# Output projection: the first two token tiles go column chunk by column chunk together, and the relative-bias table is built first

## The edit

The rel/one-hot loads, the three matmuls and the store of the bias table move from behind `vg` to the top of the program, on the same engines. In the output projection tiles 0 and 1 are taken as a pair: 15 matmuls of chunk 1 for each, the `oc7` matmul of chunk 0 for each, then what is left of chunk 1, chunk 2, chunk 3, each for tile 0 and tile 1. The normalization of tile 0 comes after chunk 3 of tile 1, where it came after chunk 1 of tile 1.

```diff
+        S.dma("sp", [plain_dma(relx[0:32, :], d_rel.ap()),
+                     plain_dma(ohs[:, :, :], d_oh.ap().rearrange("p (r u) -> p r u", u=384))], "s_c6", writes=["relx", "ohs"])
+        S.op("dve", lambda e: e.memset(relx[32:33, :], -30000.0), writes=["relx32"])
+        S.op("dve", lambda e: e.tensor_copy(out=relrep[:, :, :], in_=relx[:, :].unsqueeze(1).broadcast_to([33, 16, 8])),
+             reads=["relx", "relx32"], writes=["relrep"])
+        for r in range(3):
+            b = nextbank()
+            S.op("pe", lambda e, b=b, r=r: e.matmul(psf[b][:, 0:384], lhsT=relrep[:, :, :].rearrange("p a h -> p (a h)"),
+                                                  rhs=ohs[:, r, :], start=True, stop=True),
+                 reads=["relrep", "ohs"], writes=[f"ps{b}"])
+            S.op("dve", lambda e, b=b, r=r: e.tensor_copy(out=gsb[:, r, :], in_=psf[b][:, 0:384]),
+                 reads=[f"ps{b}"], writes=["gsb"])
+        S.dma("sp", plain_dma(bass.AP(d_g, 0, [[3 * GROW, 8], [GROW, 3], [1, GROW]]), gsb[0:8, :, :]), "s_g",
+              reads=["gsb"], writes=["g"])
...
-        S.dma("sp", [plain_dma(relx[0:32, :], d_rel.ap()),
-                     plain_dma(ohs[:, :, :], d_oh.ap().rearrange("p (r u) -> p r u", u=384)),
-                     plain_dma(identf[:, :], d_ident.ap()),
+        S.dma("sp", [plain_dma(identf[:, :], d_ident.ap()),
                      plain_dma(validf[:, :], d_valid.ap())],
-              "s_c0", after=["ring3"], writes=["identf", "validf", "relx", "ohs"])
+              "s_c0", after=["ring3"], writes=["identf", "validf"])
...
-        def wo_mm(t):
+        def wo_parts(t):
...
-            gs = [c_group(c) for c in range(1, 4)]
-            if t == 0:
-                for g in gs:
-                    run_mms(g, 15)
-                c0_part()
-            else:
-                c0_part()
+            return c0_part, [c_group(c) for c in range(1, 4)]
+
+        def wo_mm(t):
+            c0_part, gs = wo_parts(t)
+            c0_part()
             run_mms(gs[0], 16)
-            if t >= 1:
-                ln1_B(t - 1)
+            ln1_B(t - 1)
             for g in gs[1:]:
                 run_mms(g, 16)
-            if t >= 2:
-                tr1_tile(t - 2)
+            tr1_tile(t - 2)
...
-        for t in range(8):
+        pair = [wo_parts(t) for t in range(2)]
+        for _, gs in pair:
+            run_mms(gs[0], 15)
+        for c0_part, _ in pair:
+            c0_part()
+        for c in range(3):
+            for t, (_, gs) in enumerate(pair):
+                run_mms(gs[c], 16)
+                if c == 2:
+                    ln1_A(t)
+        ln1_B(0)
+        for t in range(2, 8):
             wo_mm(t)
             ln1_A(t)
         ln1_B(7)
```

More of the change, by code:

```diff
@@ L445, in build_program @@
         S.op("dve", lambda e: e.memset(eps[:, :], LN_EPS), writes=["eps"])
-        S.op("dve", lambda e: e.memset(relx[32:33, :], -30000.0), writes=["relx32"])
         S.op("dve", lambda e: e.tensor_copy(out=identb[:, :], in_=identf[:, :]), reads=["identf"], writes=["identb"])
@@ L449, in build_program @@
              reads=["validf"], writes=["vones"])
-        S.op("dve", lambda e: e.tensor_copy(out=relrep[:, :, :], in_=relx[:, :].unsqueeze(1).broadcast_to([33, 16, 8])),
-             reads=["relx", "relx32"], writes=["relrep"])
         def load_xTh(tb):
@@ L484, in build_program @@
         run_all([vg_group(1, t) for t in range(8)])
[L485 to L493, removed]
         S.alias(["ohs", "relx", "relx32", "relrep", "gsb", "identf"], ["xTh0"])
```

## What the kernel has to compute

```python
bias = rel_bias[t5_bucket(jnp.maximum(steps, 0) * dilation)].transpose(2, 0, 1)
scores = scores + bias[None, :, None, None]          # 8 dilated heads, 3 patterns
...
mix = jnp.concatenate([o_dil, o_sg, o_mem], axis=-1) @ w_out[l]  # (B,S,2048) @ (2048,2048)
x = layer_norm(DEEPNORM_ALPHA * x + mix, ln1_g[l], ln1_b[l])
f = (jax.nn.silu(x @ w_gate[l]) * (x @ w_up[l])) @ w_down[l]
x = layer_norm(DEEPNORM_ALPHA * x + f, ln2_g[l], ln2_b[l])
```

## Where the time went without the edit

| What | Value |
|---|---|
| Time, median of 3 runs | 1659.28 us (1658.54 to 1661.97) |
| The profiled execution: time; span of its slowest core, 6 | 1660.26 us; 1658.4 us |
| Spans of cores 0 to 7 | 1656.6, 1644.7, 1656.0, 1635.7, 1635.6, 1655.1, 1658.4, 1636.4 us |
| TensorE busy | 1607.6 us, 97% of the span |
| VectorE busy from 660 to 680 us | 18.41 of 20 us |
| Granted TensorE clock, 600 to 640 and 640 to 660 us | 0.86 and 0.85 (1.00 before and after) |
| TensorE's wait for `woc`, cores 0, 2, 5, 6 | 12.5, 11.8, 10.5, 14.2 us |
| The same, core 7; cores 3 and 4 | 0.2 us; none listed |

### One profiled run, no edit

The page is one execution under the profiler, slowest core; times in us unless marked ns, Lnnn a source line. Parts: engine busy times, 40 slices in busy tenths (PEclk is TensorE's granted clock), DMA queues, the critical chain, the costliest instruction groups (busy, mean ns, idle before and its releaser), DMA issues.

```text
span 1658.4 us, 27518 instructions; the slowest of 8 cores (1635.6 to 1658.4 us)
## 1 busy us (share of the span) xinstructions
PE 1607.6 (97%) x11126; PEld 998.5 (60%) x11126; DVE 485.3 (29%) x737; ACT 274.1 (17%) x477; POOL 95.3 (6%) x135
## 2 busy tenths in 40 slices
PE   5999999999999996999999999999999999999997
PEld 2788877455555552444444444444444478888996
DVE  0063100166666673981111111111111101120248
ACT  0110111254444430341000000000000000000000
POOL 3100000000000000000010010000000000001000
PEclk9999999999999997999999999999999999999998
DMA  9999663225434897455466484444444254444443
GB/s 142 154 172 175 125 108 76 44 50 93 79 70 76 141 177 167 164 153 109 77 109 114 77 146 77 77 76 77 77 76 77 50 204 71 71 71 75 87 128 153
DMA packets 138470, 175.90 MB, mean 106 GB/s; under 512 B 54467, under 2 KB 85443, under 8 KB 136812
## 3 DMA queue, kind: packets, MB, share of 16 engines
q0 software_dynamic: 63024, 114.30, 43.1%
q1 hardware_dynamic: 75324, 59.85, 13.5%
HBM read 265.31 MB, written 23.11 MB: 174 GB/s over the span
## 4 chain that ended last, share of the span: by engine, by line
PE 86%; DMA 7%; SPq 4%; DVE 1%; issue 1%; POOL 1%; ACT 0%; DVEq 0%; ACTq 0%; POOLq 0%
PE psf L354 63%; PE psf L1168 19%; SPq L290 4%; DMA ring<-winsg 3%; DMA woc<-wout 2%; DMA trilf<-tril 2%; POOL xTo L287 0%; PE psf L1050 0%; PE psf L709 0%; PE psf L710 0%; PE psf L732 0%; PE psf L734 0%; PE psf L733 0%; PE psf L735 0%; DVE vg L365 0%
## 5 line engine op out<-in xcount | busy, mean ns | idle before, releaser
L354 PE MATMUL psf<-x1T,gu 128*128 128x512 bf16 x2816 | 608.4, 379 | 0.4 <-ACT sgt L1077 0.4
L354 PEld LDWEIGHTS psf<-x1T,gu 128*128 128x128 bf16 x2816 | 275.3, 98 | 332.2 <-issue 0.8
L1080 DVE TENSOR_TENSOR hTa<-psf,sgt 128x512 bf16<-128x512 f32 x64 | 44.3, 692 | 386.3 <-PE psf L354 376.4
L354 PE MATMUL psf<-xTo,ring 128*128 128x512 bf16 x640 | 153.3, 379 | 0.0
L1077 ACT ACTIVATE sgt<-psf 128x512 f32<-128x512 f32 x88 | 52.5, 597 | 532.8 <-PE psf L354 530.9
L354 PE MATMUL psf<-xTh,ring 128*128 128x512 bf16 x512 | 126.8, 379 | 0.0
L1168 PE MATMUL psf<-wdB,hTa 128*128 128x256 bf16 x1024 | 117.0, 273 | 0.0
L354 PE MATMUL psf<-ring,xTh 128*128 128x256 bf16 x1024 | 112.3, 273 | 0.0
L354 PEld LDWEIGHTS psf<-ring,xTh 128*128 128x128 bf16 x1024 | 100.2, 98 | 11.8
L1168 PEld LDWEIGHTS psf<-wdB,hTa 128*128 128x128 bf16 x1024 | 99.8, 98 | 11.4
L354 PE MATMUL psf<-woc,ocatT 128*128 128x512 bf16 x384 | 88.6, 391 | 14.2 <-DMA woc<-wout 14.2
(11 more groups left out here) (158 smaller groups left out, 1419.6 us busy)
## 6 DMA issues: line engine op xcount, KB each, us to landing
gu<-wgu POOLq DMA_DIRECT2D x44, 1024.0 KB, 8.9
wdB<-wd POOLq DMA_DIRECT2D x16, 704.0 KB, 12.4
wdA<-wd POOLq DMA_DIRECT2D x12, 704.0 KB, 12.4
xTh<-xTh POOLq DMA_DIRECT2D x8, 1024.0 KB, 52.7
ring<-winqk POOLq DMA_DIRECT2D x8, 1024.0 KB, 12.2
woc<-wout POOLq DMA_DIRECT2D x8, 1024.0 KB, 17.3
Y<-x1d SPq DMA_DIRECT2D x8, 1024.0 KB, 10.0
vd<-vst SPq DMA_DIRECT2D x96, 64.0 KB, 8.5
```

Source lines behind the costliest of these rows:

```text
L354: return [(lambda e, ps, k=k: e.matmul(ps, lhsT=lhs(k), rhs=rhs(k), start=(k == 0), stop=(k == n - 1))) for k in range(n)]
L1080: S.op("dve", lambda e: e.tensor_tensor(out=hT_ap(f_, slice(tb * 512, (tb + 1) * 512)), in0=ps, in1=sgt[tb][:, :], op=ALU.mult), reads=[bn ...
```

## Forecast, written ahead of the run

TensorE was taken to bound the kernel, and the weights at the slow cores' output projection. From 1659.3 us, minus 7.7 for the pair, minus 1.5 for the table, plus 1 for VectorE, gave 1651 us, range 1645.5 to 1656.

## Timing with the edit

The kernel needs nearly the same time, 0.49% less.

| What | Before | After |
|---|---|---|
| Time, median of 10 runs | 1661.51 us | 1653.77 us |
| Ratio, 95% interval | | 0.9951, 0.9941 to 0.9961 |
| The profiled execution: time; span of its slowest core, 6 in both | 1660.26 us; 1658.4 us | 1655.35 us; 1653.5 us |
| Spans of cores 0 to 7 (us) | 1656.6, 1644.7, 1656.0, 1635.7, 1635.6, 1655.1, 1658.4, 1636.4 | 1634.8, 1651.3, 1634.4, 1641.9, 1637.3, 1646.5, 1653.5, 1633.8 |
| Granted TensorE clock, 600 to 640 and 640 to 660 us, core 6 | 0.86, 0.85 | 1.00, 0.74 |

The change is faster by 0.49%: 8.1 us by the ratio (0.0049 x 1661.51; 6.5 to 9.8 by the interval). One of the ten runs of each kernel (1873.37 and 1896.8 us) fell into a slower state of the chip, which the medians count and the ratio leaves out.

The account below looks back on a forecast made before the run.

Parts of the forecast that it names:

- The main step: At the slow cores' output projection, tile 1's matmuls fill the waits for chunks 2 and 3: 7.7 us gained on core 6.
- the two small terms: Table's matmuls moved under the starting wait, 1 to 2 us gained; VectorE's load behind the pair, 1 us lost.
- First term: Output projection, core 6: tile 1 done at about 651.6 us instead of 659.3, 7.7 us gained; similar on cores 0, 2, 5.
- Second term: At the start, the table's matmuls, some 2 us, move under a 19.1 us wait: 1 to 2 us gained.
- Part may come back: Some of the earlier table's gain may be lost at the load of `trilf`, landing at 91.3: 1 to 2 us gained.
- Third term: Behind the pair, VectorE is busy 18.41 of 20 us and tile 0's later normalization delays its residual reload: 1 us lost.
- The rival: At the start, late table inputs delay TensorE's first matmul some 10 us: 1661 to 1663 us; own chance unstated, slower 0.07.

## Looking back

### Why the prediction was right, and which of its terms were not

The prediction was 1651 us and the measured median 1653.77 us, inside the range. The gain was forecast at 8.2 us and measured at 8.1 by the ratio; most of the 2.8 us between the two times is the kernel before, whose median was 1659.28 us in the three runs that the prediction had and 1661.51 us in ten. The main step held, in its mechanism and, over several cores, in its size. Of the two small terms beside it neither was seen, and as they had opposite signs they nearly cancelled.

**The main cause is the pair.** Before, the cores that end last had 15 matmuls of work for each chunk of `w_out` that hadn't landed, and core 6 waited 14.2 us in all for two of them. The change puts tile 1's matmuls of chunks 1 and 2 into these waits; the loads keep their place in their queue. With the pair alone, the table left where it was, the kernel ran at 0.9917 of before (0.9888 to 0.9946), and with the table moved alone at 0.9987 (0.9972 to 1.0002), so the pair carries the whole gain of 0.9951. On the cores that waited, the time from the landing of chunk 3 to the end of tile 1 fell from 17.0 us (mean of five cores, 16.5 to 17.6) to 9.5 (mean of six cores in two profiles, 8.7 to 10.1), which is 7.5 us. When 16 matmuls were put back behind the landing, the mean of four cores was 12.9 us.

**First term, the pair: 7.7 us forecast, 7.5 us on average, 4.9 on the profiled core.** The prediction gave the 32 matmuls left behind the landing 8.7 us: 15 in 4.97 us, as before, and 17 at the full clock's 0.216 us each. On core 6 they took 10.1 us. The step that was too short there is the time at the lower clock: half the clock was granted for 5.8 us, where it had been 3.2 us in the kernel before. With the wait filled by unused matmuls the granted clock stayed at 1.00 and the 32 took 6.9 us. The other 1.5 us on core 6 is the landing, 644.3 us where it was 642.75: TensorE freed the load's buffer 2.0 us later than before (it was issued at 612.5 and not at 610.5 us), for the next reason. One execution doesn't make this a property of the change: on the core that ended last the landing lay between 636.6 and 644.5 us in the other profiles with a wait.

**Second term, the earlier table: 1 to 2 us forecast, none seen on the cores that end last.** "Part may come back" was the right doubt at the wrong place. The place was not the load of `trilf`: on core 6 TensorE's waits behind VectorE's `vst`, to which the chain led from that load before, shrank from 2.8 to 0.9 us. It was the last block of the value projection's weights. TensorE frees its buffer at the same time with and without the earlier table, so its load was issued at 79.1 us (79.2 before) and landed at 125.9. On core 6, TensorE was ready for it 3.3 us before that; in the kernel before, the block was there when TensorE came, at 126.9. The wait ate the lead, and the clock fell: the next 32 matmuls took 2.7 us more than those behind them, and the core began its last head's work 2 us later than before. Undisturbed cores did keep a lead: on one chip the fastest core of a run ended at 1633.6 us on average, and at 1635.4 when nine unused matmuls stood where the table's had been. But these cores don't set the time: with those nine matmuls the ratio was 0.9954, without them 0.9957. Whether the early table costs the last cores something on average stays open: the pair alone and the whole change were timed on different chips, and their intervals overlap.

**Third term, VectorE's backlog: 1 us lost forecast, nothing lost.** The prediction feared that VectorE, busy behind the pair and with tile 0's normalization later, would hold TensorE up there. From the end of the pair to the end of the program both profiles take 999.1 us on core 6, and 999 to 1000 us on every other core. VectorE is no less busy there (18.47 of 20 us from 660 to 680 us, 18.41 before), but it has taken in work ahead of the landing that it used to find behind it: it was busy 26.9 of the 40 us from 600 to 640 us, where it was 17.8 before.

**The rival, the table's inputs landing late and TensorE's first matmul slipping by 10 us, didn't happen.** `relrep` is ready at 4.8 us and the three products are done at 9.1 us, while the first input block lands at 19.8 us, and TensorE begins on it at 20.0, within the 18.7 to 20.3 us that the cores waited before. These loads were issued at 1.1 and 1.5 us, and the first block of weights at 1.6; `trilf`, the prediction's model for them, was issued at 65 us among running streams. That this is why they landed sooner was not tried.

So the gain came out right because the pair was sized nearly right, which was earned, and because 1.5 us too much for the table stood beside 1 us too much for VectorE, which was luck.

### What to carry to other kernels

Where a wait for weights can't be made shorter, put work of a later tile that needs only what has landed ahead of it, and count the time from the landing to the end of the block: what stands behind the landing is what the program pays. Count part of the matmuls behind a long wait at the lower clock: here that cost 1.5 to 2.9 us behind each of 14 waits of 3.0 to 8.2 us for the last chunk of weights. Time that is saved ahead of a wait for a transfer is worth nothing on the cores whose transfer is late, so look for the next landing behind the place of a saving before it goes into the sum.

### What the runs showed of the hardware

- What the lower clock costs behind a wait didn't grow with the wait. In four profiles with the pair, 14 waits of 3.0 to 8.2 us for chunk 3 of `w_out` were followed by 32 matmuls of 128x512 in 8.5 to 10.0 us; behind five waits of 0.2 to 1.9 us, for chunk 2 or 3, they took 7.1. The shortest of the 14 was followed by 9.9 us, the longest by 9.7. With the projection tile by tile and the table moved alone, four waits of 3.1 to 4.0 us were followed by 15 matmuls at the full clock, so the cost is not sure to come. On core 6 after a wait of 7.1 us the granted clock was 0.50, the lower of the two levels of 1.2 and 2.4 GHz, for 5.8 us of dense matmuls, and then 1.00. The Trainium skill says in "TensorE: Matmul & The Clock Gate", section "HAM oscillation — how this bites in real kernels", that waits on DMA between bursts of matmuls throttle the clock. By that, keeping the engine busy should keep the clock; the trace agrees, with 1.00 and 6.9 us for 32 matmuls when unused ones filled the wait.
- Behind shorter waits the clock fell on some cores and not on others. For the last block of the value weights, the 3.7 us wait at 122 us was followed by 32 matmuls of 128x256 in 6.17 us and a 2.6 us wait of another run by 5.32, against 3.49 at the full clock; of waits of 2.0 to 2.3 us some were followed by the slow 32 and some by the fast.
- Late weights are not bound to a core. The eight spans differ by some 20 us in the profiles before and after, and which cores are last is not told by the kernel: on one chip core 0 of the kernel before ended at 1636.6 us in one run and at 1662.3 in another. What makes a core's transfers late was not tried.
